# Decoder block: matmul groups of the out-projection issued one tile ahead of its norm, and the final norm issued inside the FFN-down loop

## The chip, the cores and the metric

The kernel runs on one Trainium2 chip, on all 8 of its cores. Each core takes one of the 8 sequences of the batch and computes the whole block for it; the cores do not talk to each other. The metric is the device time in microseconds of the slowest core. Engines are named as in the profile: PE does matmuls, PEld its weight loads, DVE and ACT work on vectors, POOL and SP mostly start transfers (ACT can start them too). Every engine works through its own instructions in the order in which they are written; a wait for a semaphore holds up all that is behind it on that engine.

## The reference

Only the second half of the block is touched by the change. With `merged` the gated sum of a retention branch and a block-sparse attention branch (2048 positions x 2048 channels per core, D_FF = 5632):

```
x  = x + merged @ w_out[l]
h2 = rmsnorm(x, ffn_norm_w[l])                      # x * rsqrt(mean(x*x) + eps) * w
up = causal_dwconv(h2 @ w_ffn_up[l], conv_w[l], conv_b[l])
a, b = jnp.split(up, 2, axis=-1)
x  = x + (silu(a) * b) @ w_ffn_down[l]
return rmsnorm(x, final_norm_w)
```

## The kernel before

A small framework (`fw`) records which semaphore each buffer's last write and last reads will raise, and puts the waits ahead of the instruction that needs them. There is no scheduler: each engine's order is the order of the Python code. `fw.op` issues an instruction, `fw.dma` a transfer from the named engine (line 133 for all of them). `partial=True` on a write means that it waits for the buffer's readers, but not for its other writers. `fw.barrier()` makes every engine wait for all that has been issued.

The sequence is cut into 16 tiles of 128 positions (t = 0 to 15). The stages that matter here, each closed by a barrier:

**Out-projection** (`p5`, lines 895 to 953). `w_out` stands in on-chip memory (`o_wout`, 16 transfers from POOL). For each tile t: `loads5(t + 1)` starts on SP the loads of the next tile's merged activations (`o_mgt`, 512 KB, 2 buffers) and of its rows of x (`o_xb`, 1024 KB, 2 buffers). Four groups of 16 matmuls, one for each 512 output columns, go to banks 0 to 3 of PSUM (64 matmuls, `mm`, line 406). After each group DVE adds the result into `o_xb` (line 933). SP then writes the tile to DRAM (`X2`, `scr_x<-o_xb`). `rms_tile` (lines 352 to 358) squares and sums the row on ACT, takes a root on ACT and a reciprocal on DVE; DVE scales the row into `o_xn` (line 938; the only buffer of that name, which the squaring also uses as scratch). PE transposes it in 16 steps (line 946), and ACT copies the transposed halves into `h2T` (line 949). Only then come the next tile's matmuls.

**FFN up** (`p6`): 5632 matmuls on `h2T`, conv and gate; its result goes to DRAM as `GT` (`scr_gt`).

**FFN down** (`p7`, lines 1034 to 1074). Four passes q = 0 to 3, each over 512 output columns, each over all 16 tiles: 64 steps k. The pass's weights `d_wd` (44 pieces of 128 KB after conversion) come from POOL one pass ahead. In step k SP first starts the loads of step k + 2: the tile of `GT` (`d_gtt`, 1408 KB, 3 buffers) and a quarter of the tile of X2 (`d_x2q`, 256 KB). PE does 44 matmuls into one of 8 banks, DVE adds X2 to them (line 1069) into `d_x3q` (2 buffers), and SP writes that 256 KB to DRAM (`X3`, `scr_x<-d_x3q`).

**Final norm** (`p8`, lines 1077 to 1104), after the barrier: the weight row spread over 128 partitions is loaded (`e_wbc`, 1024 KB), and for each tile SP loads a whole row tile of X3 (`e_x3t`, 1024 KB, 2 buffers, one tile ahead), ACT squares, sums and takes the root, DVE the reciprocal and the scaled row into `e_ot` (line 1099, 2 buffers), and SP writes `out`.

Of the kernel before, what the change touches and what calls it, by code (L numbers as in the profile page):

```python
# [242 lines left out]
def build_nc(stage=99, debug=False):  # L243
# [42 lines left out]
    with ExitStack() as top:  # L286
# [609 lines left out]
        with ExitStack() as p5:  # L896
            wout = fw.sb(p5, "o_wout", [128, KC, D], BF16)
            bWo = [fw.buf("o_wout")] * KC
            for kc in range(KC):
# [20 lines left out]
            NT5 = NT if stage >= 5 else 0  # L920
            if NT5:
                loads5(0)
            for t in range(NT5):
                s_ = t % 2
                if t + 1 < NT5:
                    loads5(t + 1)
                x2t, b_x2t = xb5[s_], bXb5[s_]
                for cg in range(4):
                    bi = next_bank(0, 4)
                    for kc in range(KC):  # L930
                        mm(PS[bi][:, :], mgt[s_][:, kc * 128:(kc + 1) * 128], wout[:, kc, cg * 512:(cg + 1) * 512],
                           kc == 0, kc == KC - 1, [bMgt[s_], bWo[kc]], bPS[bi], kc == KC - 1, kc > 0)
                    fw.op("dve", lambda e, cg=cg, bi=bi: e.tensor_tensor(
                        out=x2t[:, cg * 512:(cg + 1) * 512], in0=PS[bi][:, :], in1=x2t[:, cg * 512:(cg + 1) * 512],
                        op=ALU.add), reads=[bPS[bi], b_x2t], writes=[b_x2t])
                fw.dma("sp", X2[t * 128:(t + 1) * 128, :], x2t[:], reads=[b_x2t], writes=[b_X2p[s_]], partial=True)
                rms_tile("p5", x2t[:], b_x2t, ss5, sd5, rstd5, t, bSt5[t], xn5, b_xn5)
                fw.op("dve", lambda e, t=t: e.scalar_tensor_tensor(  # L938
                    out=xn5[:], in0=x2t[:], scalar=rstd5[:, t:t + 1], in1=wbc2[:], op0=ALU.mult, op1=ALU.mult),
                    reads=[b_x2t, bSt5[t], b_wbc2], writes=[b_xn5])  # L940
                ba, bb = (4, 5) if s_ == 0 else (6, 7)
                for half, bi in ((0, ba), (1, bb)):
                    pv = PS[bi][:].bitcast(BF16)
                    for c8 in range(8):
                        c = half * 8 + c8
                        fw.op("pe", lambda e, c=c, c8=c8, pv=pv: e.transpose(
                            pv[:, c8 * 128:(c8 + 1) * 128], xn5[:, c * 128:(c + 1) * 128], ident[:]),
                            reads=[b_xn5, b_const], writes=[bPS[bi]], signal=(c8 == 7), partial=(c8 > 0))
                    fw.op("act", lambda e, half=half, pv=pv, t=t: e.activation(
                        out=h2T[:, half * 8:(half + 1) * 8, t * 128:(t + 1) * 128],  # L950
                        in_=pv.rearrange("p (c n) -> p c n", n=128), func=AF.Copy),
                        reads=[bPS[bi]], writes=[bH2[t // 4]], partial=True)
            fw.barrier()

        if debug and stage == 5:
# [74 lines left out]
            fw.wait_buf("sp", b_d6)  # L1030
            return nc, dram, dbg

        b_X3 = fw.bufs_n("scr_x3", 2)
        with ExitStack() as p7:
            wd = [fw.sb(p7, f"d_wd{i}", [128, NFF, 512], BF16) for i in range(2)]
            bWd = [[fw.buf(f"d_wd{i}_")] * NFF for i in range(2)]
# [37 lines left out]
            fw.barrier()

        b_out = fw.bufs_n("out", 2)
        with ExitStack() as p8:
            wbc3 = fw.sb(p8, "e_wbc", [128, D], F32)
            b_wbc3 = fw.buf("e_wbc")
            fw.dma("sp", wbc3[:], fin_nw.partition_broadcast(128), writes=[b_wbc3])  # L1080
            x3t = [fw.sb(p8, f"e_x3t{i}", [128, D], F32) for i in range(2)]
            bX3t = fw.bufs_n("e_x3t", 2)
            ot = [fw.sb(p8, f"e_ot{i}", [128, D], F32) for i in range(2)]
            bOt = fw.bufs_n("e_ot", 2)
            junk8 = fw.sb(p8, "e_junk", [128, D], BF16)
            b_junk8 = fw.buf("e_junk")
            ss8 = fw.sb(p8, "e_ss", [128, NT], F32)
            sd8 = fw.sb(p8, "e_sd", [128, NT], F32)
            rstd8 = fw.sb(p8, "e_rstd", [128, NT], F32)
            bSt8 = fw.bufs_n("e_st", NT)  # L1090
            NT8 = NT if stage >= 8 else 0
            if NT8:
                fw.dma("sp", x3t[0][:], X3[0:128, :], reads=b_X3, writes=[bX3t[0]])
            for t in range(NT8):
                s_ = t % 2
                if t + 1 < NT8:
                    fw.dma("sp", x3t[1 - s_][:], X3[(t + 1) * 128:(t + 2) * 128, :], reads=b_X3, writes=[bX3t[1 - s_]])
                rms_tile("p8", x3t[s_][:], bX3t[s_], ss8, sd8, rstd8, t, bSt8[t], junk8, b_junk8)
                fw.op("dve", lambda e, s_=s_, t=t: e.scalar_tensor_tensor(
                    out=ot[s_][:], in0=x3t[s_][:], scalar=rstd8[:, t:t + 1], in1=wbc3[:], op0=ALU.mult, op1=ALU.mult),  # L1100
                    reads=[bX3t[s_], bSt8[t], b_wbc3], writes=[bOt[s_]])
                fw.dma("sp", out[t * 128:(t + 1) * 128, :], ot[s_][:], reads=[bOt[s_]], writes=[b_out[s_]], partial=True)
            fw.wait_buf("sp", b_out[0])
            fw.wait_buf("sp", b_out[1])
# [38 lines left out]
```

How the kernel before makes its waits and increments, by code:

```python
    def _wait(self, e, tok):  # L76
        sem, val = tok
        k = id(sem)
        if e.waited.get(k, 0) >= val:
            return
        e.eng.wait_ge(sem, val)
        e.waited[k] = val
        e.nwaits += 1
# [28 lines left out]
    def op(self, en, fn, reads=(), writes=(), signal=True, partial=False):  # L112
        e = self.E[en]
        self._deps(e, reads, writes, partial)
        inst = fn(e.eng)
        e.ninst += 1
        if signal:
            e.seq += 1
            inst.then_inc(e.sem, 1)
            tok = (e.sem, e.seq)
        else:
            tok = (e.sem, e.seq + 1)
        self._record(tok, reads, writes, partial)
        return inst
# [1 line left out]
    def dma(self, qn, out, in_, reads=(), writes=(), partial=False, **kw):  # L126
        e = self.E[qn]
        (dst,) = writes
        self._deps(e, reads, writes, partial)
        if dst.dsem is None:
            dst.dsem = self.stack.enter_context(self.nc.semaphore("dsem_" + dst.name))
            self.nsem += 1
        inst = e.eng.dma_start(out=out, in_=in_, **kw)
        dst.dcount += 1
        inst.then_inc(dst.dsem, 16)
        tok = (dst.dsem, 16 * dst.dcount)
        e.ninst += 1
        self._record(tok, reads, writes, partial)
        return inst
```

## Time and profile before

| | us |
|---|---|
| time before, median of 2 runs (5011.36 to 5044.41) | 5027.89 |
| profiled execution: its time | 5019.7 |
| its span, slowest core (core 0) | 5018.2 |
| spans of the other seven cores | 4971.2 to 4999.4 |
| out-projection, first matmul to the last add | 2580.2 to 2956.9 |
| FFN up, first matmul to the last of its vector work | 2976.7 to 4203.5 |
| wait for the first weights of FFN down | to 4268.1 |
| FFN down, first matmul to the last add | 4268.1 to 4894.1 |
| final norm, barrier to the end of the span | 4896.7 to 5018.2 |

Times are microseconds from the start of the span. In a timeline a row gives the start, the duration, the engine (SPq is SP starting a transfer), the line, the operation, what it writes and reads by the program's names without buffer numbers (so `scr_x` is X2 or X3), how many are merged in the row, and in brackets how long the engine had been idle and what released it. "Landing" of a transfer is counted from its issue.

### The profile page before, as it was taken

Reading aid. Unit: us, or ns where it says so; the run is one execution under the profiler, and the core shown is the slowest. Engines: PE = TensorE matmul, PEld = TensorE weight load, DVE = VectorE, ACT = ScalarE, POOL = GpSimd, SP = SyncE. Lnnn points to the kernel's source line nnn. Section 1 sums busy time; section 2 is a strip of 40 time slices with the busy share of each in tenths; the row PEclk is TensorE's granted clock in tenths of the full one; section 3 lists DMA queues with packets and bytes.
Section 4 is the critical chain, followed back from the end, with each engine's and each line's share of the span. In section 5 each row is a group of like instructions: output and inputs, shape, how many; then the busy total and the mean of one; then the engine's idle time right before and its main releaser. Section 6 shows DMA issues by size and latency. Waiting matters only on the chain.

```text
span 5018.2 us, 49851 instructions; the slowest of 8 cores (4971.2 to 5018.2 us)
## 1 busy us (share of the span) xinstructions
PE 4091.1 (82%) x18974; PEld 1864.6 (37%) x19336; DVE 1511.9 (30%) x1431; ACT 1186.7 (24%) x1778; POOL 333.7 (7%) x404
## 2 busy tenths in 40 slices
PE   1688788859877939999937779999999994999990
PEld 1333333324333414444413334444444441444440
DVE  2344333323453332111112224444444442000003
ACT  4122323322122111111101124444444442000003
POOL 0100000000000000001000000000000003011000
PEclk9989999979999969999968889999999997999995
DMA  3621200034212044444363355444444435899977
GB/s 135 78 28 22 25 13 9 9 60 44 34 26 26 9 101 51 51 51 51 38 146 105 105 99 61 56 59 55 59 57 57 59 43 103 216 223 233 240 186 278
DMA packets 600105, 414.22 MB, mean 83 GB/s; under 512 B 530048, under 2 KB 553088, under 8 KB 580096
## 3 DMA queue, kind: packets, MB, share of 16 engines
q0 software_dynamic: 426240, 132.15, 25.8%
q1 hardware_dynamic: 173632, 278.87, 18.7%
q8 instruction: 158, 2.59, 0.2%
q14 instruction: 75, 0.61, 0.0%
HBM read 448.71 MB, written 90.18 MB: 107 GB/s over the span
## 4 chain that ended last, share of the span: by engine, by line
PE 73%; DVE 10%; DMA 7%; ACT 5%; issue 3%; another core or an unknown queue 1%; POOL 0%; SPq 0%; DVEq 0%; ACTq 0%; POOLq 0%
PE ps L406 36%; PE ps L345 27%; PE ps L690 8%; DVE m_rec L576 2%; DMA wring<-w_in 1%; DMA m_rp<-m_rr 1%; DMA e_x3t<-scr_x 1%; DMA d_gtt<-scr_gt 1%; DVE r_nrm L805 1%; DVE r_W L770 1%; ACT r_Wb L773 1%; DVE p_xn L379 1%; DVE o_xn L938 1%; DMA d_wd<-w_ffn_down 1%
## 5 line engine op out<-in xcount | busy, mean ns | idle before, releaser
L345 PE MATMUL ps<-h2T,wring 128*128 128x512 bf16 x5519 | 1212.2, 380 | 18.4 <-DMA wring<-w_ffn_up 12.4
L345 PEld LDWEIGHTS ps<-h2T,wring 128*128 128x128 bf16 x5632 | 551.6, 98 | 678.7 <-issue 15.9
L406 PE MATMUL ps<-d_wd,d_gtt 128*128 128x512 bf16 x2760 | 612.6, 382 | 85.7 <-DMA d_wd<-w_ffn_down 73.3
L1008 DVE SCALAR_TENSOR_TENSOR f_y<-f_u,f_convw,f_y 128x2048 f32<-128x2048 f32 x176 | 413.9, 2352 | 714.9 <-ACT f_y L1001 705.4
L690 PE MATMUL ps<-hT,wring 128*128 128x512 bf16 x2008 | 464.1, 392 | 76.5 <-DMA wring<-w_in 31.7
L406 PE MATMUL ps<-hT,wring 128*128 128x512 bf16 x2006 | 451.7, 380 | 73.2 <-DMA wring<-w_in 71.0
L406 PEld LDWEIGHTS ps<-d_wd,d_gtt 128*128 128x128 bf16 x2816 | 276.3, 98 | 422.0 <-issue 95.8
L345 PE MATMUL ps<-hT,wring 128*128 128x512 bf16 x1504 | 346.2, 390 | 41.8 <-DVE m_rr L477 22.5
L998 ACT ACTIVATE f_u<-ps 128x512 f32<-128x512 f32 x352 | 210.6, 598 | 706.4 <-PE ps L345 706.4
L690 PEld LDWEIGHTS ps<-hT,wring 128*128 128x128 bf16 x2048 | 204.9, 100 | 336.2 <-issue 110.8
L406 PEld LDWEIGHTS ps<-hT,wring 128*128 128x128 bf16 x2048 | 200.8, 98 | 314.7 <-issue 74.4
L406 PE MATMUL ps<-o_wout,o_mgt 128*128 128x512 bf16 x1000 | 250.4, 414 | 69.9 <-DMA o_wout<-w_out 67.3
L1001 ACT ACTIVATE f_y<-ps,f_convb,f_convw 128x512 f32<-128x512 f32 x352 | 272.0, 773 | 0.0
L868 DVE TENSOR_TENSOR g_tt<-ps,g_sg 128x512 f32<-128x512 f32 x128 | 88.5, 692 | 566.5 <-PE ps L406 515.1
L565 ACT ACTIVATE m_E<-ps 128x512 bf16<-128x512 f32 x320 | 190.8, 597 | 279.3 <-PE ps L406 279.3
L133 POOL DMA_DIRECT2D wring<-w_in x88 | 100.7, 1150 | 2282.2 <-PE ps L406 534.4
L1069 DVE TENSOR_TENSOR d_x3q<-ps,d_x2q 128x512 f32<-128x512 f32 x64 | 44.3, 692 | 646.3 <-PE ps L406 646.3
L345 PEld LDWEIGHTS ps<-hT,wring 128*128 128x128 bf16 x1536 | 152.8, 100 | 231.8 <-issue 62.9
L576 DVE RECIPROCAL m_rec<-ps 128x512 f32<-128x512 f32 x32 | 107.5, 3358 | 393.0 <-PE ps L406 393.0
L406 PE MATMUL ps<-m_E,m_vtok 128*128 128x512 bf16 x320 | 134.7, 421 | 106.4 <-DVE m_oout L577 96.9
L352 ACT ACTIVATE e_junk<-e_x3t 128x2048 bf16<-128x2048 f32 x16 | 30.6, 1910 | 773.8 <-DMA e_x3t<-scr_x 773.8
L865 ACT ACTIVATE g_sg<-ps 128x512 f32<-128x512 f32 x128 | 76.4, 597 | 579.1 <-PE ps L406 579.1
(118 smaller groups left out, 2967.6 us busy)
## 6 DMA issues: line engine op xcount, KB each, us to landing
d_gtt<-scr_gt SPq DMA_DIRECT2D x64, 1408.0 KB, 11.6
wring<-w_in POOLq DMA_DIRECT2D x88, 512.0 KB, 7.1
wring<-w_ffn_up POOLq DMA_DIRECT2D x88, 512.0 KB, 6.6
scr_gt<-f_g SPq DMA_DIRECT2D x44, 512.0 KB, 3.8
d_wd<-w_ffn_down POOLq DMA_DIRECT2D x176, 128.0 KB, 38.9
p_xt<-x SPq DMA_DIRECT2D x16, 1024.0 KB, 5.9
o_xb<-x SPq DMA_DIRECT2D x16, 1024.0 KB, 5.2
scr_x<-o_xb SPq DMA_DIRECT2D x16, 1024.0 KB, 5.4
```

The lines of the kernel that those rows point to most:

```text
L133: inst = e.eng.dma_start(out=out, in_=in_, **kw)
L345: fw.op("pe", lambda e, kc=kc, bi=bi, j=j: e.matmul(PS[bi][:, :], wt[:, kc, :], aT[:, kc, j * 512:(j + 1) * 512], start=(kc == 0), stop=(k ...
L379: fw.op("dve", lambda e, s=s, t=t: e.scalar_tensor_tensor(out=xn[s][:], in0=xt[s][:], scalar=rstd[:, t:t + 1], in1=wbc[:], op0=ALU.mult, o ...
L406: fw.op("pe", lambda e: e.matmul(out_ap, lhsT, rhs, start=start, stop=stop), reads=reads, writes=[wbuf], signal=signal, partial=partial)
L565: fw.op("act", lambda e: e.activation(out=Es[p % 3][:], in_=PS[sbk][:, :], func=AF.Exp, scale=SCALE), reads=[bPS[sbk]], writes=[bE[p % 3]])
L576: fw.op("dve", lambda e: e.reciprocal(rec[:], PS[7][:, :]), reads=[bPS[7]], writes=[b_rec])
L690: fw.op("pe", lambda e, kc=kc, bi=bi, j=j, wt=wt: e.matmul(PS[bi][:, :], wt[:, kc, :], hT[:, kc, j * 512:(j + 1) * 512], start=(kc == 0), ...
L865: fw.op("act", lambda e, i=i: e.activation(out=sg[k2 + i][:], in_=PS[base + i][:, :], func=AF.Sigmoid), reads=[bPS[base + i]], writes=[bSg ...
L868: fw.op("dve", lambda e, i=i: e.tensor_tensor(out=tt_[k2 + i][:], in0=PS[base + 2 + i][:, :], in1=sg[k2 + i][:], op=ALU.mult), reads=[bPS[ ...
L998: fw.op("act", lambda e: e.activation(out=u_[:, 2 + j * 512: 2 + (j + 1) * 512], in_=ps[:, :], func=AF.Copy), reads=[bps], writes=[bu_], p ...
L1001: fw.op("act", lambda e: e.activation(out=y_[:, j * 512:(j + 1) * 512], in_=ps[:, :], func=AF.Identity, scale=convw[:, 2 * 88 + chn: 2 * 8 ...
L1008: fw.op("dve", lambda e, u_=u_, y_=y_, tap=tap, sh_=sh_, chn=chn: e.scalar_tensor_tensor(out=y_[:], in0=u_[:, 2 - sh_: 2 - sh_ + S], scala ...
```

## The change

In the out-projection the tile's work is split into two functions: `mmgroup5(t)` holds the matmuls, the adds and the write of X2; `norm5(t)` holds the norm, the transposes and the copies. The loop issues `mmgroup5(t + 1)` ahead of `norm5(t)`. Both tiles 0 and 1 are loaded ahead of the loop; `loads5(t + 2)` comes after `norm5(t)`. Numbers of buffers stay.

In FFN down the stage for the final norm is gone. Its buffers are allocated beside those of FFN down (without `e_ot`; the scaled row is written over `e_x3t`), `e_wbc` is loaded at the head of the stage, and the last pass (q = 3) calls `final8(t)` after each tile's write of X3. Both transfers of `final8` start from ACT. `b_X3` has 4 entries now, of which the last pass writes to the last two; `final8` names all four as read.

```
             NT5 = NT if stage >= 5 else 0
-            if NT5:
-                loads5(0)
-            for t in range(NT5):
+
+            def mmgroup5(t):
                 s_ = t % 2
-                if t + 1 < NT5:
-                    loads5(t + 1)
                 x2t, b_x2t = xb5[s_], bXb5[s_]
...
                 fw.dma("sp", X2[t * 128:(t + 1) * 128, :], x2t[:], reads=[b_x2t], writes=[b_X2p[s_]], partial=True)
+
+            def norm5(t):
+                s_ = t % 2
+                x2t, b_x2t = xb5[s_], bXb5[s_]
                 rms_tile("p5", x2t[:], b_x2t, ss5, sd5, rstd5, t, bSt5[t], xn5, b_xn5)
...
+            if NT5:
+                loads5(0)
+                loads5(1)
+                mmgroup5(0)
+            for t in range(NT5):
+                if t + 1 < NT5:
+                    mmgroup5(t + 1)
+                norm5(t)
+                if t + 2 < NT5:
+                    loads5(t + 2)
             fw.barrier()
...
-        b_X3 = fw.bufs_n("scr_x3", 2)
+        b_X3 = fw.bufs_n("scr_x3", 4)
+        b_out = fw.bufs_n("out", 2)
...
+            def final8(t):
+                s_ = t % 2
+                fw.dma("act", x3t[s_][:], X3[t * 128:(t + 1) * 128, :], reads=b_X3, writes=[bX3t[s_]])
+                rms_tile("p8", x3t[s_][:], bX3t[s_], ss8, sd8, rstd8, t, bSt8[t], junk8, b_junk8)
+                fw.op("dve", lambda e: e.scalar_tensor_tensor(
+                    out=x3t[s_][:], in0=x3t[s_][:], scalar=rstd8[:, t:t + 1], in1=wbc3[:], op0=ALU.mult, op1=ALU.mult),
+                    reads=[bX3t[s_], bSt8[t], b_wbc3], writes=[bX3t[s_]])
+                fw.dma("act", out[t * 128:(t + 1) * 128, :], x3t[s_][:], reads=[bX3t[s_]], writes=[b_out[s_]], partial=True)
             if seq7:
+                fw.dma("sp", wbc3[:], fin_nw.partition_broadcast(128), writes=[b_wbc3])
                 load_wd(0)
...
+                xb_ = b_X3[(2 if q == 3 else 0) + s_]
                 fw.dma("sp", X3[t * 128:(t + 1) * 128, q * 512:(q + 1) * 512], x3q[s_][:], reads=[bX3q[s_]],
-                       writes=[b_X3[s_]], partial=True)
-            fw.barrier()
...
+                       writes=[xb_], partial=True)
+                if q == 3:
+                    final8(t)
```

The order of the instructions shows three places. First SP, at the start of the out-projection; `scr_x<-o_xb` is the write of X2. Before:

```order
L133 DMA o_mgt<-scr_mg 128x2048
L133 DMA o_xb<-x 128x2048
L133 DMA o_mgt<-scr_mg 128x2048
L133 DMA o_xb<-x 128x2048
L133 DMA scr_x<-o_xb 128x2048
L133 DMA o_mgt<-scr_mg 128x2048
L133 DMA o_xb<-x 128x2048
```

and after:

```order
L133 DMA o_mgt<-scr_mg 128x2048
L133 DMA o_xb<-x 128x2048
L133 DMA o_mgt<-scr_mg 128x2048
L133 DMA o_xb<-x 128x2048
L133 DMA scr_x<-o_xb 128x2048 x2
L133 DMA o_mgt<-scr_mg 128x2048
L133 DMA o_xb<-x 128x2048
```

Before, the loads of tile 2 stand behind the write of tile 0; now they stand behind the writes of tiles 0 and 1, and so it goes on for each later tile.

Second DVE in the out-projection of the changed kernel, from its first row on (L930 are the adds, L939 the scaled row; before, each four adds were followed by the reciprocal and the scaled row of the same tile):

```order
L930 TENSOR_TENSOR o_xb<-ps,o_xb 128x512 x8
L358 RECIPROCAL o_rstd<-o_sd 128x1
L939 SCALAR_TENSOR_TENSOR o_xn<-o_xb,o_rstd,o_wbc 128x2048
L930 TENSOR_TENSOR o_xb<-ps,o_xb 128x512 x4
L358 RECIPROCAL o_rstd<-o_sd 128x1
L939 SCALAR_TENSOR_TENSOR o_xn<-o_xb,o_rstd,o_wbc 128x2048
```

The reciprocal and the scaled row of tile t have moved behind the four adds of tile t + 1.

Third the last pass of FFN down in the changed kernel, DVE and then ACT (L1101 is the add that was L1069, L1082 the scaled row of the final norm). Before, DVE had its 64 adds in a row, and ACT nothing until the barrier:

```order
L1101 TENSOR_TENSOR d_x3q<-ps,d_x2q 128x512
L358 RECIPROCAL e_rstd<-e_sd 128x1
L1082 SCALAR_TENSOR_TENSOR e_x3t<-e_x3t,e_rstd,e_wbc 128x2048
L1101 TENSOR_TENSOR d_x3q<-ps,d_x2q 128x512
L358 RECIPROCAL e_rstd<-e_sd 128x1
L1082 SCALAR_TENSOR_TENSOR e_x3t<-e_x3t,e_rstd,e_wbc 128x2048
```

```order
L133 DMA e_x3t<-scr_x 128x2048
L352 ACTIVATE e_junk,e_ss<-e_x3t 128x2048
L355 ACTIVATE e_sd<-e_ss,epst 128x1
L133 DMA out<-e_x3t 128x2048
L133 DMA e_x3t<-scr_x 128x2048
L352 ACTIVATE e_junk,e_ss<-e_x3t 128x2048
```

Between two adds DVE now has the reciprocal and the scaled row of the earlier tile, and ACT has the load of a tile behind the store of the one before it.

## Rows read from the trace of the kernel before

**Rows 1.** Windows: length, busy us by engine, granted clock, DMA share, GB/s.
```profile
2580.00:2980.00 400.00, 282.15 (x1264) 134.45 (x1289) 84.65 (x100) 69.05 (x81) 9.15 (x8) 0.84 0.33 101
4208.00:4268.00 60.00, 0.00 (x0) 0.00 (x0) 0.00 (x0) 0.00 (x0) 46.57 (x88) 0.50 1.06 195
4742.00:4880.00 138.00, 137.31 (x628) 62.57 (x640) 9.81 (x15) 0.00 (x0) 0.00 (x0) 1.00 0.78 205
4897.00:5018.00 121.00, 0.00 (x0) 0.00 (x0) 40.16 (x32) 38.03 (x49) 0.00 (x0) 0.50 0.80 286
```

**Rows 2.** Waits of PE: who waited for whom, us, times, longest.
```profile
PE ps L946 <- DVE o_xn L938: 102.6, 16, 7.6
```

**Rows 3.** Timeline, one tile of the out-projection.
```profile
2669.50 0.69 DVE L933 TENSOR_TENSOR o_xb<-ps,o_xb 128x512 f32<-128x512 f32 x1 [2.76 <-PE ps L406]
2670.27 0.32 SPq L133 DMA_DIRECT2D scr_x<-o_xb  x1
...
2670.75 0.32 SPq L133 DMA_DIRECT2D o_mgt<-scr_mg  x1
...
2673.05 2.35 DVE L938 SCALAR_TENSOR_TENSOR o_xn<-o_xb,o_rstd,o_wbc 128x2048 bf16<-128x2048 f32 x1
...
2675.65 1.86 PE L946 MATMUL ps<-ident,o_xn 128*128 128x128 bf16 x16 [6.33 <-DVE o_xn L938]
...
2677.31 15.89 PE L406 MATMUL ps<-o_wout,o_mgt 128*128 128x512 bf16 x63
...
2693.38 0.69 DVE L933 TENSOR_TENSOR o_xb<-ps,o_xb 128x512 f32<-128x512 f32 x1 [2.76 <-PE ps L406]
```

**Rows 4.** Windows within that tile, columns as in rows 1.
```profile
2674.40:2681.10 6.70, 5.45 (x25) 3.02 (x26) 0.99 (x1) 1.94 (x2) 0.00 (x0) 0.50 0.65 230
2681.20:2693.30 12.10, 11.95 (x55) 5.26 (x54) 2.08 (x3) 0.00 (x0) 0.00 (x0) 1.00 0.00 0
```

**Rows 5.** Timeline of PE at a shorter pause, in the attention stage.
```profile
417.19 0.38 PE L406 MATMUL ps<-m_E,m_vtok 128*128 128x512 bf16 x1 [4.04 <-DVE m_oout L577]
...
418.81 0.63 PE L406 MATMUL ps<-m_qT,m_kT 128*128 128x512 bf16 x1
```

**Rows 6.** Transfers issued between 2580 and 2960: count, KB each, median landing.
```profile
o_xb<-x SPq DMA_DIRECT2D x14, 1024.0 KB, 5.2
o_mgt<-scr_mg SPq DMA_DIRECT2D x14, 512.0 KB, 5.7
```

**Rows 7.** Timeline, last adds of the first and of the last tile, out-projection.
```profile
2597.02 0.69 DVE L933 TENSOR_TENSOR o_xb<-ps,o_xb 128x512 f32<-128x512 f32 x1 [2.76 <-PE ps L406]
...
2956.22 0.69 DVE L933 TENSOR_TENSOR o_xb<-ps,o_xb 128x512 f32<-128x512 f32 x1 [2.76 <-PE ps L406]
...
2963.48 1.94 ACT L949 ACTIVATE h2T<-ps 128x1024 bf16<-128x1024 bf16 x2 [4.08 <-PE ps L946]
```

**Rows 8.** Timeline, add of the first, second and last tile of the last pass.
```profile
4750.93 0.69 DVE L1069 TENSOR_TENSOR d_x3q<-ps,d_x2q 128x512 f32<-128x512 f32 x1 [8.80 <-PE ps L406]
...
4760.43 0.69 DVE L1069 TENSOR_TENSOR d_x3q<-ps,d_x2q 128x512 f32<-128x512 f32 x1 [8.81 <-PE ps L406]
...
4893.38 0.69 DVE L1069 TENSOR_TENSOR d_x3q<-ps,d_x2q 128x512 f32<-128x512 f32 x1 [8.80 <-PE ps L406]
```

**Rows 9.** Last pass: its `d_gtt` loads, then landings of its `d_x3q` writes.
```profile
d_gtt<-scr_gt SPq DMA_DIRECT2D x14, 1408.0 KB, 8.8
...
DMA to landing us min/median/max: 3.3/3.9/4.3
```

**Rows 10.** Timeline, one tile of the final norm.
```profile
4956.50 0.32 SPq L133 DMA_DIRECT2D e_x3t<-scr_x  x1
...
4963.59 1.91 ACT L352 ACTIVATE e_junk<-e_x3t 128x2048 bf16<-128x2048 f32 x1 [2.88 <-DMA e_x3t<-scr_x]
...
4966.42 2.35 DVE L1099 SCALAR_TENSOR_TENSOR e_ot<-e_x3t,e_rstd,e_wbc 128x2048 f32<-128x2048 f32 x1 [0.17 <-DVE e_rstd L358]
...
4968.84 0.34 SPq L133 DMA_DIRECT2D out<-e_ot  x1
```

**Rows 11.** Tile `e_x3t`: landing of its 16 loads, all of the final norm.
```profile
DMA to landing us min/median/max: 6.8/7.1/12.9
```

**Rows 12.** Page, transfers of the whole program: count, KB each, median landing.
```profile
out<-e_ot SPq DMA_DIRECT2D x16, 1024.0 KB, 5.1
```

More of the change, by code:

```diff
@@ L936, in build_nc @@
                 fw.dma("sp", X2[t * 128:(t + 1) * 128, :], x2t[:], reads=[b_x2t], writes=[b_X2p[s_]], partial=True)
+            def norm5(t):
+                s_ = t % 2
+                x2t, b_x2t = xb5[s_], bXb5[s_]
                 rms_tile("p5", x2t[:], b_x2t, ss5, sd5, rstd5, t, bSt5[t], xn5, b_xn5)
-                fw.op("dve", lambda e, t=t: e.scalar_tensor_tensor(
+                fw.op("dve", lambda e: e.scalar_tensor_tensor(
                     out=xn5[:], in0=x2t[:], scalar=rstd5[:, t:t + 1], in1=wbc2[:], op0=ALU.mult, op1=ALU.mult),
@@ L948, in build_nc @@
                             reads=[b_xn5, b_const], writes=[bPS[bi]], signal=(c8 == 7), partial=(c8 > 0))
-                    fw.op("act", lambda e, half=half, pv=pv, t=t: e.activation(
+                    fw.op("act", lambda e, half=half, pv=pv: e.activation(
                         out=h2T[:, half * 8:(half + 1) * 8, t * 128:(t + 1) * 128],
@@ L1042, in build_nc @@
             bX3q = fw.bufs_n("d_x3q", 2)
+            wbc3 = fw.sb(p7, "e_wbc", [128, D], F32)
+            b_wbc3 = fw.buf("e_wbc")
+            x3t = [fw.sb(p7, f"e_x3t{i}", [128, D], F32) for i in range(2)]
+            bX3t = fw.bufs_n("e_x3t", 2)
+            junk8 = fw.sb(p7, "e_junk", [128, D], BF16)
+            b_junk8 = fw.buf("e_junk")
+            ss8 = fw.sb(p7, "e_ss", [128, NT], F32)
+            sd8 = fw.sb(p7, "e_sd", [128, NT], F32)
+            rstd8 = fw.sb(p7, "e_rstd", [128, NT], F32)
+            bSt8 = fw.bufs_n("e_st", NT)
             def load_wd(q):
@@ L1054, in loads7 @@
                        writes=[bX2q[k % 3]])
+            def final8(t):
+                s_ = t % 2
+                fw.dma("act", x3t[s_][:], X3[t * 128:(t + 1) * 128, :], reads=b_X3, writes=[bX3t[s_]])
+                rms_tile("p8", x3t[s_][:], bX3t[s_], ss8, sd8, rstd8, t, bSt8[t], junk8, b_junk8)
+                fw.op("dve", lambda e: e.scalar_tensor_tensor(
+                    out=x3t[s_][:], in0=x3t[s_][:], scalar=rstd8[:, t:t + 1], in1=wbc3[:], op0=ALU.mult, op1=ALU.mult),
+                    reads=[bX3t[s_], bSt8[t], b_wbc3], writes=[bX3t[s_]])
+                fw.dma("act", out[t * 128:(t + 1) * 128, :], x3t[s_][:], reads=[bX3t[s_]], writes=[b_out[s_]], partial=True)
             if seq7:
+                fw.dma("sp", wbc3[:], fin_nw.partition_broadcast(128), writes=[b_wbc3])
                 load_wd(0)
@@ L1071, in build_nc @@
                       reads=[bPS[bi], bX2q[s3]], writes=[bX3q[s_]])
+                xb_ = b_X3[(2 if q == 3 else 0) + s_]
                 fw.dma("sp", X3[t * 128:(t + 1) * 128, q * 512:(q + 1) * 512], x3q[s_][:], reads=[bX3q[s_]],
-                       writes=[b_X3[s_]], partial=True)
-            fw.barrier()
[L1076 to L1104, printed above, removed]
+                       writes=[xb_], partial=True)
+                if q == 3:
+                    final8(t)
+            if seq7:
+                fw.wait_buf("sp", b_out[0])
+                fw.wait_buf("sp", b_out[1])
             fw.barrier()
```

## The prediction

> **What bounds the kernel now.** I read the windows by stage first, because the change touches two places whose limits differ [rows 1]. In the out-projection PE is busy for 282 of 400 us at a mean granted clock of 0.84. In the last pass of FFN down PE is busy for 137.3 of 138 us at full clock, with the DMA engines at a share of 0.78; in the final norm PE does nothing for 121 us while DMA is at 0.80, DVE and ACT at a third each. Next the waits of PE: 102.6 us in 16 waits go to the scaled row `o_xn` [rows 2]. The timeline of one tile shows why: last add at 2669.50, scaled row at 2673.05, transposes at 2675.65, next matmul group at 2677.31, last add again at 2693.38 [rows 3]. The period is 23.88 us. Of it 7.81 lie between the add and the next group. The other 16.07 are the group: its adds stand 3.455 apart at full clock (2.76 idle and 0.69 busy in the first and last row), so four sub-groups take 13.82, and 0.3 is the drain; the 1.9 left is the half clock. The windows say so: 0.50 (the 1.2 GHz level) from 2674.4 to 2681.1, after PE's pause of 6.3 us, and 1.00 from then on [rows 4].
>
> On paper the change can win the 7.8 us of 15 tiles here, and most of the 121 us of the final norm. I follow each queue to see what of this arrives.
>
> **Out-projection: the stall moves from the norm to a load.** SP works in order. The load of `o_mgt` for tile t + 2 now stands behind the write of X2 of tile t + 1, which waits for the last add of group t + 1. Group t + 2 is the next matmul group on PE. So the load that used to have a whole group to hide behind is issued just before it is needed. Call the start of the last add A. SP issues the write at A + 0.77 and the load at A + 1.25 [rows 3], it lands 5.7 later [rows 6]: group t + 2 starts at A + 6.95, where it was A + 7.81. The norm of tile t is not hidden either: on DVE its reciprocal and scaled row stand behind the adds of group t + 1. They start at about A + 0.75 and end at A + 3.3, the transposes run from A + 3.5 to A + 5.4 and fall into the wait for the load. The load of `o_xb` is issued when the scaled row is done, A + 3.4, lands at A + 8.6 [rows 6], and is first needed by an add at A + 10.4: hidden by 1.8 us.
>
> The period without a half clock is 6.95 + 13.82 + 0.31 = 21.1. PE pauses twice, 3.6 us ahead of the transposes and 1.5 behind them. A single pause of 4.04 is enough in this trace to bring matmuls of 0.63 instead of 0.38 us about a microsecond later [rows 5], so I count on the half clock. Its cost is unknown. Bounds: 0 (clock stays up), and 3.4, half of the 6.7 us stretch of [rows 4] if all of it falls on the group. Before, 1.9 was paid because the transposes, which ran just ahead of the group, took up part of the stretch; now a pause stands between, so I take 2.8, nearer to the upper bound: period 23.9, no better than before. The stage: the first group's last add stays at 2597.02 [rows 7]; group 1 follows at once, 2610.8; 14 periods of 23.9 end at 2945.4, against 2956.2: -10.8. The tail grows. Before, the copies start 7.3 after the last add, some 6.5 after the squaring starts [rows 7]. Now the transposes and copies of tile 14 come first, and the squaring of tile 15 waits for them, since it writes `o_xn`: the copies of tile 14 end at about A + 6.5, then squaring, root, scaled row and transposes take 6.5 as before, so the copies of tile 15 start at A + 13.0: +5.7. **Sum: -5** (bounds -45 without a half clock, +3 with 3.4).
>
> **Head of FFN down.** `e_wbc` (1024 KB) now goes ahead of the weights, in a window where the DMA share is 1.06 [rows 1]. At the 286 to 195 GB/s of those rows it takes 3.7 to 5.4 us; some of it overlaps the start of the queue. **+3** (0 to 5.4).
>
> **Last pass of FFN down: one chain.** `final8(t)` makes a ring out of four queues. DVE adds tile t; SP writes X3, which takes w to land; ACT waits for that and loads the tile, r to land; ACT squares, DVE scales; and the add of tile t + 1 stands behind this on DVE. ACT too has the store of t ahead of the load of t + 1. Nothing runs two tiles deep. PE is not in the ring: its group takes 9.5 [rows 8], and it runs ahead by two `d_gtt` buffers, so even half-clock groups there are hidden. The period is
>
> p = 0.77 (add to write) + w + 0.05 + r + 5.18 (4963.59 to 4968.77) + 0.1 = 6.1 + w + r [rows 10].
>
> For w I take 3.9, the median of this pass (3.3 to 4.3) [rows 9]. For r the final norm shows 6.8 to 12.9, median 7.1, with one 1024 KB store in flight [rows 11]. Here the neighbour is the `d_gtt` load of 1408 KB, issued right behind the write of X3, whose own landing in this pass is 8.8 [rows 9]. I take 8.2, between the two rows and nearer to the second: p = 18.2, against 9.5 before. The end: first add of the pass at 4750.93 [rows 8], 16 periods = 291.2, the last store 5.1 [rows 12]; the last two tiles have no `d_gtt` load beside them (w and r shorter by 1.5 and 1.1 each: -5.2), and ACT loads its table once more (+1.3). Together 292.4, against 5018.2 - 4750.93 = 267.3: **+25**. So the 125 us behind the last add are removed, and the pass is stretched from 142.5 to about 273 between its first and last add. The ring breaks even at p = 16.6.
>
> On r the notes say more. The Trainium skill, "DMA: Bandwidth & Descriptors", section "Queues, rings and completion order": the queues of SP and ACT are separate rings on the same 16 engines, served in turn packet by packet. By this rule the load from ACT need not wait for all of `d_gtt`, but shares with it and gains nothing from having its own queue. With r as the plain 7.1 of [rows 11] the sum would be 5025; with 8.8, the landing of the neighbour it shares with, 5053. No row before shows ACT's queue in use.
>
> **Sum.** 5018.2 - 5 + 3 + 25 = 5041.2 of span; the execution's time is 1.5 above its span: **5043** against its own 5019.7, +0.5%. The median shown (5027.89) is 8 above that execution, its two runs 33 apart; the number may shift by as much.
>
> **Rivals.**
> (a) *Both pipelines work.* For it: the code is written so, and PE would have only 13.8 + 1.9 a tile. Then the out-projection falls to a period of 15.7, -126 with the first group and +6 of tail. Against it: the order on SP and DVE above. Even then the pass could not stay at 9.5 a tile: its transfers take 0.78 x 9.5 = 7.4 us of all engines, those of the final norm 0.80 x 121 / 16 = 6.1 [rows 1], together 13.5: 202.5 from the first add of the pass to the last, and 21.2 behind it (0.8 + w 3.3 + r 6.8 + 5.2 + 5.1). 4750.9 + 223.7 - 120 + 3 + 1.5: about 4860.
> (b) *The clock stays up in the out-projection.* The two pauses are each shorter than 4.04. -45 in place of -5: 5003.
> (c) *A lighter ring.* w 3.3 and r 6.8, the least of [rows 9, 11]: p = 16.2, 5011; for it, the DMA engines rest while ACT and DVE work.
> (d) *A heavier ring, slower by over 2%.* 1024 KB stored, 256 written, 1664 and 1024 loaded all fall between one scaled row and the next load's landing; at the 286 GB/s of [rows 1] these 4.06 MB take 14.2 us, p about 20 already; with r = 12.9, the largest of [rows 11], and w = 4.3, p = 23.3 and the time 5125. It decides from p = 23.0 on.
>
> **How the numbers follow.** The forecast (two rings, half clock, p from 16.6 to 21) 0.60; (b) 0.12; (c) 0.13; (a) 0.05; (d) with p over 21, 0.10, of which 0.07 lies beyond 2%. The range must take in (b), (c) and the milder part of (d): (b) and (c) together give 4971, which I cut a little, p = 22 with +3 in the out-projection gives 5112. Range 4980 to 5110. Faster by over 2% (about what a measurement of this kernel can tell from no change) is (a) alone: 0.05. Slower by over 2%: 0.07. Within: 0.88.
>
> **What would show it.** Out-projection: PE's wait for `o_xn` falls to some 3.6 us a tile and a new one, of some 1.5 us, for `o_mgt<-scr_mg` appears; last adds 23 to 24 apart, granted clock about 0.84 still. Last pass: adds 18 apart, DVE waiting for the root of ACT, ACT for `e_x3t<-scr_x` and for the write of X3, PE for `d_gtt`; the end some 25 us after the last add. I am wrong if PE finds `o_mgt` landed, if the granted clock is near 1.00 in the out-projection, or if the adds of the last pass stand closer than 16 or further than 21 apart.

## The result

The changed kernel takes 1.0087 times the time of the kernel before, 95% interval 1.0047 to 1.0128: slower by 0.9%, some 44 us. The forecast was +0.5% and 4980 to 5110 us. Many executions of this program, of either kernel, are disturbed by up to 14%, the changed kernel's median of 15 (5284.5 us) among them; the ratio leaves those out. The fastest run took 5035.67 us, of the kernel before 5002.8.

The profiled execution took 5075.06 us, on its slowest core (core 3) 5073.6 us of span. Windows of this core: the out-projection, one tile of it in two parts, and the last pass with the final norm. The columns are those of [rows 1]:

```profile
2588.00:2962.00 374.00, 283.81 (x1264) 129.15 (x1264) 80.59 (x94) 65.19 (x79) 0.00 (x0) 0.81 0.29 104
...
2656.10:2666.20 10.10, 10.10 (x48) 4.46 (x46) 2.08 (x3) 0.00 (x0) 0.00 (x0) 1.00 0.00 0
2669.80:2679.90 10.10, 7.17 (x31) 3.63 (x32) 0.00 (x0) 4.12 (x5) 0.00 (x0) 0.55 0.55 187
4752.00:5053.00 301.00, 169.96 (x661) 69.70 (x658) 46.10 (x45) 35.74 (x46) 0.00 (x0) 0.76 0.60 188
```

The out-projection has kept its half clock (0.81 over the stage, against 0.84 in [rows 1]). The last pass, which was PE's at 0.99 of the time, now has PE busy for 170 of 301 us, and the DMA share is no higher than 0.60.

The waits of PE (who waited for whom, us in total, times, longest):

```profile
PE ps L406 <- DMA d_gtt<-scr_gt: 113.6, 20, 9.8
...
PE ps L947 <- DVE o_xn L939: 61.1, 16, 6.4
PE ps L406 <- DMA o_mgt<-scr_mg: 31.5, 14, 2.7
```

The wait for the scaled row has fallen from the 102.6 us of [rows 2] to 61.1, and 31.5 us for the load of `o_mgt` are new. The wait for `d_gtt` is new too; it is not a cause. PE waits because SP starts those loads behind a write of X3 that comes late.

One tile of the out-projection, to be laid beside [rows 3]:

```profile
2666.57 0.69 DVE L930 TENSOR_TENSOR o_xb<-ps,o_xb 128x512 f32<-128x512 f32 x1 [2.76 <-PE ps L406]
...
2667.34 0.32 SPq L133 DMA_DIRECT2D scr_x<-o_xb  x1
2667.44 2.35 DVE L939 SCALAR_TENSOR_TENSOR o_xn<-o_xb,o_rstd,o_wbc 128x2048 bf16<-128x2048 f32 x1
2667.82 0.32 SPq L133 DMA_DIRECT2D o_mgt<-scr_mg  x1
...
2670.04 1.86 PE L947 MATMUL ps<-ident,o_xn 128*128 128x128 bf16 x16 [3.65 <-DVE o_xn L939]
...
2674.60 16.10 PE L406 MATMUL ps<-o_wout,o_mgt 128*128 128x512 bf16 x64 [2.69 <-DMA o_mgt<-scr_mg]
...
2690.88 0.69 DVE L930 TENSOR_TENSOR o_xb<-ps,o_xb 128x512 f32<-128x512 f32 x1 [2.76 <-PE ps L406]
```

Two pauses instead of one, and the second ends with a landing. And one turn of the ring in the last pass (the ring is the chain write of X3, load of the tile, norm, next add; w is the time from the issue of the write to the load that waits for its landing, r the time from the issue of the load to the squaring that waits for it):

```profile
4857.10 0.68 DVE L1101 TENSOR_TENSOR d_x3q<-ps,d_x2q 128x512 f32<-128x512 f32 x1
4857.26 0.34 ACTq L133 DMA_DIRECT2D out<-e_x3t  x1
4857.91 0.32 SPq L133 DMA_DIRECT2D scr_x<-d_x3q  x1
4858.38 1.15 SPq L133 DMA_DIRECT2D d_gtt<-scr_gt  x1
...
4865.46 0.33 ACTq L133 DMA_DIRECT2D e_x3t<-scr_x  x1
...
4872.73 1.91 ACT L352 ACTIVATE e_junk<-e_x3t 128x2048 bf16<-128x2048 f32 x1 [18.27 <-DMA e_x3t<-scr_x]
...
4875.49 2.35 DVE L1082 SCALAR_TENSOR_TENSOR e_x3t<-e_x3t,e_rstd,e_wbc 128x2048 f32<-128x2048 f32 x1
4877.76 0.68 DVE L1101 TENSOR_TENSOR d_x3q<-ps,d_x2q 128x512 f32<-128x512 f32 x1
```

From add to add 20.66 us. The write of X3 goes out at 4857.91, and ACT can start the load only at 4865.46, 7.55 later (w); the load takes 7.27 (r). Two windows, from the write to the squaring and from there to the next add:

```profile
4857.91:4872.73 14.82, 6.64 (x23) 2.46 (x22) 0.00 (x0) 0.00 (x0) 0.00 (x0) 0.69 0.91 275
4872.73:4877.76 5.03, 5.03 (x22) 2.19 (x21) 2.43 (x3) 2.29 (x3) 0.00 (x0) 0.90 0.00 0
```

So the 0.60 of the pass is a mean of two states: the DMA engines are nearly full (0.91) while the ring waits for them, and stand still (0.00) while ACT and DVE compute. In one row each, for the tile `d_x3q` in the last pass: its 16 adds, and the landings of its writes.

```profile
L1101 DVE TENSOR_TENSOR d_x3q<-ps,d_x2q x16: 682/684/692, 4752.4 to 5053.6; 128x512 f32<-128x512 f32 x16
...
DMA to landing us min/median/max: 3.2/7.5/8.5
```

(5053.6 - 4752.4) / 15 = 20.1 us a tile, against 9.5 in [rows 8]; and the writes land in 7.5, against the 3.9 of [rows 9].

### The profile page after: what moved, and what is told of

The parts are those of the page before. It is cut to its first block, busy times and chain, and to the rows that moved or that the text cites. A ratio compares the mean times of both kernels' runs of the same rounds, so it can differ in the third digit from the quotient of the medians.

```text
span 5073.6 us, 50206 instructions; the slowest of 8 cores (5001.4 to 5073.6 us)
## 1 busy us (share of the span) xinstructions
PE 4156.9 (82%) x19336; PEld 1870.7 (37%) x19336; DVE 1509.0 (30%) x1431; ACT 1184.9 (23%) x1778; POOL 333.7 (7%) x404
## 3 DMA queue, kind: packets, MB, share of 16 engines
q1 hardware_dynamic: 169024, 245.32, 16.5%
## 4 chain that ended last, share of the span: by engine, by line
PE 71%; DMA 12%; DVE 8%; ACT 4%; issue 3%; POOL 1%; SPq 0%; DVEq 0%; ACTq 0%; POOLq 0%
PE ps L406 34%; PE ps L345 29%; PE ps L690 8%; DMA e_x3t<-scr_x 2%; DMA scr_x<-d_x3q 2%; DVE m_rec L576 2%; DMA o_mgt<-scr_mg 2%; DMA wring<-w_in 1%; DMA d_gtt<-scr_gt 1%; DMA m_rp<-m_rr 1%; DVE r_nrm L805 1%; DMA o_wout<-w_out 1%; DMA d_wd<-w_ffn_down 1%; DVE r_W L770 1%; ACT r_Wb L773 1%
## 5 line engine op out<-in xcount | busy, mean ns | idle before, releaser
L406 PE MATMUL ps<-d_wd,d_gtt 128*128 128x512 bf16 x2816 | 638.5, 390 | 193.3 <-DMA d_gtt<-scr_gt 113.6
L690 PE MATMUL ps<-hT,wring 128*128 128x512 bf16 x2048 | 463.2, 390 | 77.9 <-DMA wring<-w_in 34.5
L406 PE MATMUL ps<-hT,wring 128*128 128x512 bf16 x2048 | 455.3, 381 | 68.2 <-DMA wring<-w_in 68.2
L345 PE MATMUL ps<-hT,wring 128*128 128x512 bf16 x1536 | 360.6, 400 | 38.9 <-DVE m_rr L477 19.5
L1101 DVE TENSOR_TENSOR d_x3q<-ps,d_x2q 128x512 f32<-128x512 f32 x64 | 44.1, 690 | 516.9 <-PE ps L406 516.9
```

The source lines that it names most:

```text
L345: fw.op("pe", lambda e, kc=kc, bi=bi, j=j: e.matmul(PS[bi][:, :], wt[:, kc, :], aT[:, kc, j * 512:(j + 1) * 512], start=(kc == 0), stop=(k ...
L406: fw.op("pe", lambda e: e.matmul(out_ap, lhsT, rhs, start=start, stop=stop), reads=reads, writes=[wbuf], signal=signal, partial=partial)
L690: fw.op("pe", lambda e, kc=kc, bi=bi, j=j, wt=wt: e.matmul(PS[bi][:, :], wt[:, kc, :], hT[:, kc, j * 512:(j + 1) * 512], start=(kc == 0), ...
```

## The experiments

### Each half of the change alone

Two kernels: the kernel before with the new loop of the out-projection only, and the kernel before with `final8` in the last pass only (no other edit; the diffs are the two halves of the diff above).

> The kernel before with only the new order of the out-projection; the final norm stays a stage of its own. Theory (the load of o_mgt, issued behind the last add of the group before, takes the place of the norm as PE's wait): last adds of neighbouring tiles stand 23.9 us apart as in the profile of the changed kernel, the stage is about 11 us shorter up to the last add and its tail 6 longer, time within 0.3% of before. Rival (the overlap works and the loss of the whole change comes from the last pass being even worse): period under 18 us, time 80 or more below before.

Measured: 0.9994 of before (0.9981 to 1.0007). First and last add of the stage stand 357.2 to 358.7 us apart on the eight cores, against 368.2 to 369.5 before.

> The kernel before with only the final norm moved into the last pass of FFN down. Theory (all of the change's loss is here): adds of the last pass 20 us apart, the pass and what follows 320 us instead of 267, time about 50 us (1%) above before. Rival (part of the loss is from the out-projection): under 25 us above before.

Measured: 1.0135 of before (1.0111 to 1.0159). The profile of its slowest core, the tile `d_x3q` in the last pass:

```profile
L1090 DVE TENSOR_TENSOR d_x3q<-ps,d_x2q x16: 681/683/691, 4754.1 to 5066.1; 128x512 f32<-128x512 f32 x16
```

20.8 us a tile, and 332 us from the first of these adds to the end of the span (5086.1), where 320 was expected. So the out-projection's new order is worth nothing that can be measured, and all of the loss is in the last pass. (Its 1.35% is more than the 0.87% of both together; the intervals overlap, 1.0111 to 1.0128, and the first half alone was no gain, so I draw nothing from the difference.)

### The out-projection: an earlier load, then no pause

First the load of `o_mgt` alone is moved:

```
             for t in range(NT5):
+                if t + 2 < NT5:
+                    loadm5(t + 2)        # the o_mgt half of loads5
                 if t + 1 < NT5:
                     mmgroup5(t + 1)
                 norm5(t)
                 if t + 2 < NT5:
-                    loads5(t + 2)
+                    loadx5(t + 2)        # the o_xb half
```

> The changed kernel, but the load of o_mgt for tile t+2 is issued ahead of the matmul group of tile t+1 (it only has to wait for group t), the load of o_xb stays where it is. Theory: PE's wait for o_mgt (31.5 us in 14) disappears, the pause of 3.65 us ahead of the transposes stays and still brings the half clock, so the period falls from 23.9 to 20.5 to 22 us and the time by 27 to 48 us against the changed kernel. Rival (the half clock takes back what the shorter pause gives, since the period was 23.89 both before and after): period stays 23.9.

Measured: 1.0029 of before (0.9986 to 1.0073). That is 0.6% under the changed kernel, but the two intervals overlap (the other starts at 1.0047), so the time alone does not show the gain; the profile does. No wait of PE for `o_mgt` is left in it. First and last add of the stage on core 0, then on core 2:

```profile
L932 DVE TENSOR_TENSOR o_xb<-ps,o_xb x64: 690/692/692, 2595.5 to 2922.6; 128x512 f32<-128x512 f32 x64
```

```profile
L932 DVE TENSOR_TENSOR o_xb<-ps,o_xb x64: 690/691/693, 2563.8 to 2866.7; 128x512 f32<-128x512 f32 x64
```

327 and 303 us, against 358.5 in the changed kernel; less 24.2 for the first two groups and divided by 14, periods of 21.6 and 19.9 us. The windows of core 0 up to 2760 us, from there on, and inside one of its later groups; then of core 2 over the stage, and inside a group:

```profile
2606.00:2760.00 154.00, 125.89 (x623) 58.78 (x621) 41.32 (x49) 32.43 (x39) 0.00 (x0) 0.94 0.40 133
2760.00:2922.00 162.00, 139.15 (x559) 61.92 (x560) 33.86 (x40) 28.86 (x35) 0.00 (x0) 0.74 0.33 108
2842.50:2851.00 8.50, 8.24 (x32) 3.19 (x30) 1.47 (x3) 0.00 (x0) 0.00 (x0) 0.81 0.00 0
```

```profile
2575.00:2866.00 291.00, 238.38 (x1156) 112.04 (x1178) 74.67 (x87) 61.28 (x74) 0.00 (x0) 0.93 0.39 130
2737.00:2745.50 8.50, 8.45 (x40) 3.83 (x40) 2.08 (x3) 0.05 (x1) 0.00 (x0) 1.00 0.20 61
```

The 21.6 is a mean of two things. Up to 2760 us core 0 has the tiles of core 2, mostly 20.2 us long and a few 18.5. After that its tiles take 23.9, and the granted clock is 0.81 even in the middle of a group, where core 2 shows 1.00. Core 1 turns at the same moment; the other six cores do not, and their stages take 302 to 303 us. The pause is 3.65 us all along, so it is not what makes core 0 slower in the second half, and the number to compare is 19.9, a little under the 20.5 to 22 that were expected. The rival, which had the clock take everything back, has fallen. A pause of 3.65 us costs about 1.7 us in a tile of 20.2 and nothing in a tile of 18.5.

Then the pause ahead of the transposes is taken away too:

```
                 for cg in range(4):
+                    if prev is not None and cg == 1:
+                        norm5v(prev)     # square, root, reciprocal, scaled row of the tile before
+                    if prev is not None and cg == 3:
+                        norm5t(prev)     # its transposes and copies
...
```

> As the kernel with the early o_mgt load, and the norm of tile t is issued inside the group of tile t+1: its reciprocal and scaled row behind the first of the four adds, its transposes ahead of the fourth sub-group of matmuls. Theory: PE has no pause, the granted clock stays at 1.00 in the stage, period 13.82 for the matmuls and about 1 for 16 transposes at full clock, 14.8 us; the stage is 125 us shorter than in the changed kernel. Rival (the load of o_xb, which now waits for the scaled row, comes too late for the first add): the period stays above 17 us with DVE waiting for o_xb.

Measured: 0.9915 of before (0.9894 to 0.9937). The forecast's mechanism came half (the granted clock is 0.99 from 2606 to 2840 us on the slowest core, core 3), its rival the other half. Adds of the stage and the waits in it, slowest core:

```profile
L936 DVE TENSOR_TENSOR o_xb<-ps,o_xb x64: 681/691/692, 2583.1 to 2843.9; 128x512 f32<-128x512 f32 x64
```

```profile
DVE o_xb L936 <- DMA o_xb<-x: 109.7, 14, 9.0
...
PE ps L955 <- DVE o_xn L945: 32.3, 15, 6.3
```

The stage is 98 us shorter than in the changed kernel, a period of 16.9, not 14.8. The load of `o_xb` still stands on SP behind the write of X2, and is now what DVE waits for, 7.8 us a tile; of PE's wait for the scaled row 32.3 us are left.

### The last pass: what makes a turn of the ring 20 us

Four kernels on one chip: the changed kernel again, and three edits of it.

> The changed kernel again, as the base of the three last-pass experiments on the same chip. Period of the last pass 20.1 us, of which the write of X3 takes 7.5 to land and the load of e_x3t 7.3; 0.5 to 1.3% above before.

Measured: its slowest core at 5076.0 us of span in the profiled execution (5077.41), as in the first profile (5073.6), and 20.7 and 20.2 us a tile on cores 4 and 5, 18.4 to 18.8 on the others. Another execution took 5041.96, so single times of this kernel lie 35 us apart, and the two edits below that have no ratio are judged by their periods.

**Cut the ring.** Load one tile later, norm two tiles later, same transfers (in the last step of the loop what is left of the last two tiles follows):

```
                 if q == 3:
-                    final8(t)
+                    if t >= 1:
+                        load8(t - 1)     # of the last pass's X3 buffers reads only that tile's
+                    if t >= 2:
+                        final8(t - 2)    # norm and store, without the load
...
```

> The changed kernel, but in the last pass the load of e_x3t is issued one tile after the write of X3 it depends on, and the norm of a tile two tiles after its add, so that no tile waits for the round trip of the one before; the same transfers on the same queues. Theory (a ring of latencies made the period; with it cut, the DMA engines set it: 4.06 MB a tile at 286 GB/s is 14.2 us, or 13.5 by shares): period 13.5 to 14.5 instead of 20.1, time 75 to 100 us below the changed kernel. Rival (DMA throughput was the bound all along): period stays above 18.

Measured: 0.9891 of before (0.9832 to 0.9949), 2% under the changed kernel. Adds of the last pass on the slowest core, and its window:

```profile
L1104 DVE TENSOR_TENSOR d_x3q<-ps,d_x2q x16: 681/684/692, 4767.8 to 4951.9; 128x512 f32<-128x512 f32 x16
```

```profile
4760.00:4930.00 170.00, 151.06 (x651) 65.25 (x649) 35.22 (x35) 26.55 (x34) 0.00 (x0) 0.94 0.92 294
```

12.3 us a tile with the same bytes, and the DMA share is 0.92 where it was 0.60. The ring was the bound, not the transfers. They are the next one: even cut, the pass does not come down to the 9.5 of before, as rival (a) had it (13.5; 12.3 was measured, less also because only 14 of the 16 tiles load `d_gtt` in the last pass [rows 9]).

**Take away the neighbour on SP.** `d_gtt` is not loaded in the last pass, so its matmuls multiply old data, and the output's last quarter before the norm is not the reference's.

```
+                if k < 50:
                     fw.dma("sp", gtt[k % 3][:], GT[t], reads=b_GT, writes=[bGtt[k % 3]])
```

> The changed kernel without the loads of d_gtt in the last pass (1408 KB a tile; the matmuls read what the buffers still hold, so the last quarter of the row is not the reference's). Theory A (write and load share the engines with all that moves between one scaled row and the next load's landing, 4.06 MB): with 1.44 MB fewer, w + r falls from 14.4 to about 9.5 and the period from 20.1 to about 15.5. Theory B (w of 7.5 comes from the store of out alone, issued 0.65 us ahead of the write of X3 on ACT's queue): w stays near 7, period above 18.

Measured, in one execution: slowest core 5003.8 us, period 16.5 there and 15.4 to 16.3 on the other seven. One turn, and its window from the write to the squaring:

```profile
4869.30 0.32 SPq L133 DMA_DIRECT2D scr_x<-d_x3q  x1
...
4873.80 0.33 ACTq L133 DMA_DIRECT2D e_x3t<-scr_x  x1
4879.74 1.91 ACT L352 ACTIVATE e_junk<-e_x3t 128x2048 bf16<-128x2048 f32 x1 [13.90 <-DMA e_x3t<-scr_x]
```

```profile
4869.30:4879.74 10.44, 8.72 (x41) 3.74 (x39) 0.00 (x0) 0.00 (x0) 0.00 (x0) 1.00 0.75 251
```

w is 4.5 and r 5.9 here (4.4 and 4.9 on most cores). Both fall, and their sum of 10.4 (9.4 on most cores) is near the 9.5 of theory A. With theory B w would have stayed near 7.

**Take the store out of the way of the write.** On ACT, the store of tile t goes behind the load of tile t + 1:

```
                 fw.dma("act", x3t[s_][:], X3[t * 128:(t + 1) * 128, :], reads=b_X3, writes=[bX3t[s_]])
+                if t > 0:
+                    store8(t - 1)        # the store to out, no longer at the end of final8
...
```

> The changed kernel, but on ACT the store of tile t is issued behind the load of tile t+1 instead of ahead of it, so that nothing but the loads of d_gtt and d_x2q runs beside the write of X3. Theory A (bytes count): w falls to 3 to 4, r rises to 9 to 11, since d_gtt is then served beside the load, and the period falls only by the store's share, to 17.5 to 19. Theory B (the store alone made w long): w falls to 3 to 4, r stays 7.3, period 16.5.

Measured, in one execution: slowest core 5043.1 us, 33 below the changed kernel's profiled execution on the same chip, which is within the 35 us between that kernel's own two. Its adds, one turn, and the window from its write to its squaring:

```profile
L1106 DVE TENSOR_TENSOR d_x3q<-ps,d_x2q x16: 682/684/693, 4753.8 to 5023.3; 128x512 f32<-128x512 f32 x16
```

```profile
4865.60 0.32 SPq L133 DMA_DIRECT2D scr_x<-d_x3q  x1
...
4869.14 0.33 ACTq L133 DMA_DIRECT2D e_x3t<-scr_x  x1
...
4877.50 1.91 ACT L352 ACTIVATE e_junk<-e_x3t 128x2048 bf16<-128x2048 f32 x1 [15.35 <-DMA e_x3t<-scr_x]
```

```profile
4865.60:4877.50 11.90, 6.94 (x25) 2.58 (x23) 0.00 (x0) 0.00 (x1) 0.00 (x0) 0.78 0.91 317
```

18.0 us a tile, w 3.5, r 8.4. With no store ahead of it the write of X3 lands as in the pass of before, and the load pays part of it back: the period is within theory A's 17.5 to 19, r lies between the theories (9 to 11 and 7.3). On the eight cores the period is 17.6 to 18.2, where it was 18.4 to 20.7: moving the store wins 2 us a tile on the slowest core and less than 1 on the faster ones.

### Both stages mended

In the out-projection the edit stands beside the norm inside the group, as in the kernel without a pause:

```
...
+                if prev is not None and t + 1 < NT5:
+                    loadx5(t + 1)                       # now ahead of the write of X2
...
+                if q == 3:
+                    fw.op("dve", lambda e, s_=s_, s3=s3, bi=bi: e.tensor_tensor(out=x3t[s_][:, 1536:2048], in0=PS[bi][:, :],
+                                                                                in1=x2q[s3][:], op=ALU.add),
+                          reads=[bPS[bi], bX2q[s3]], writes=[bX3t[s_]])
+                    final8(t)            # norm and store; columns 0 to 1535 were loaded a tile ahead, from SP
+                    continue
```

> Both stages mended. Out-projection: early load of o_mgt, norm of tile t inside the group of t+1, and the load of o_xb ahead of the write of X2, since in the kernel without a pause DVE waited 109.7 us in 14 for it. Last pass: the add writes the last quarter straight into e_x3t, whose other three quarters are loaded from SP one tile ahead; the write of the last quarter to X3 and its way back are gone. Expected: out-projection period 14.8 us (first to last add 240), granted clock 1.00 there; last pass bound by the DMA engines, 3.54 MB a tile at 286 GB/s or 12.4 us; time 4.5 to 5% below the changed kernel, 3.5 to 4.5% below before. Rival for the last pass: the load of tile t+1 waits for the store of t-1, and this ring, two tiles long, of about 5.9 + 5 + 7 + 1 us, allows 9.5 us, so it does not decide unless the transfers take 1.3 times as long as before.

Measured: 0.9546 of before (0.9506 to 0.9587). The rows are of core 4, whose granted clock is 0.98 in the last pass (core 0 shows 0.81 in the last passes, from 4600 to 4700 us): windows of the out-projection and of the last pass, then first and last add of the latter.

```profile
2585.00:2795.00 210.00, 210.00 (x1152) 102.36 (x1149) 73.33 (x85) 61.24 (x72) 0.00 (x0) 1.00 0.51 171
4570.00:4732.00 162.00, 144.48 (x651) 63.54 (x649) 48.09 (x45) 35.73 (x46) 0.00 (x0) 0.98 0.89 299
```

```profile
L1123 DVE TENSOR_TENSOR e_x3t<-ps,d_x2q x16: 691/692/693, 4570.1 to 4732.5; 128x512 f32<-128x512 f32 x16
```

PE is busy for 210 of 210 us at a granted clock of 1.00 in the out-projection, and the last pass takes 10.8 us a tile with DMA at 0.89. The out-projection takes 231.0 us from first to last add (240 expected), and the 10.8 of the last pass is under the 12.4 expected; in it DVE's add still waits 79.3 us, in 14 waits, for the load of `e_x3t`. What the change was after is there, 4.5% of the time, once nothing waits for a round trip that the same tile has just begun. The two halves of this kernel were not run apart, nor was the load of `o_xb` ahead of the write.

## Why the prediction was right, and where it was off

The time was in the range, and both stages lost their gain in the way forecast: a load in the place of the norm, and a ring. The size of the ring was not right.

**Out-projection: right.** Forecast: last adds 23.9 apart, first pause 3.6, then transposes, then a wait of about 1.5 for `o_mgt`, half clock kept, 11 us won up to the last add. Measured: the adds of the two stages above stand 358.5 us apart against 369.5, -11.0; the pause is 3.65; the wait is 31.5 / 14 = 2.25 where 1.5 was forecast, with landings of 5.5 to 6.6 us (median 5.8) where [rows 6] have 5.7; the windows show 0.55 for 10.1 us of a tile, longer than the 6.7 of [rows 4] and over both pauses. The half clock was the unknown, priced at 2.8 between 0 and 3.4. On the tile shown, with the group starting at 2674.60 and the last add at 2690.88, it cost 16.28 - 14.13 = 2.15, and the group started 8.03 behind the last add, not 6.95. The later start and the smaller half clock nearly cancel (over the stage the period is 23.88), and that the period came out to a tenth is luck. The tail came as forecast: on core 3 the last copies start 12.9 us after the last add (13.0 forecast), where it was 7.3. The ratio of the first half alone, 0.9994 (0.9981 to 1.0007), agrees with a sum of -5 us, and equally with 0.

**Head of FFN down: the sign is likely, the size open.** PE's wait for the first weights is 79.8 us on this core against 73.3. As a mean over the eight cores it is 67.6 before and 71.9 in the changed kernel; of the two halves on one chip, 68.3 in the one without `e_wbc` ahead of the weights and 73.7 in the one with it. That is 4.3 and 5.4 more, where 3 (0 to 5.4) was forecast, but the cores of one kernel spread over 13 to 16 us in the same stretch.

**Last pass: the ring right, one term too small.** Forecast p = 6.1 + w + r = 18.2; on the slowest core 20.1. The 6.1 held (20.66 - 7.55 - 7.27 = 5.84). The load was sized at 8.2 and took 7.3; over the 15 turns w and r are each 7.1 in the mean. The step that failed is w, 3.9, taken from the pass of before as if its surroundings stayed the same: there `d_gtt` was beside the write, but no store. In the change the store of 1024 KB starts 0.65 us ahead of the write on the other queue, and w is 7.5. It takes both neighbours: with the store and no `d_gtt` w is 4.5, with `d_gtt` and the store moved 3.5. The first turn of the ring in the changed kernel, where there is no store yet, says the same:

```profile
4753.15 0.32 SPq L133 DMA_DIRECT2D scr_x<-d_x3q  x1
...
4756.39 0.35 ACTq L133 DMA_DIRECT2D e_x3t<-scr_x  x1
4767.59 1.91 ACT L352 ACTIVATE e_junk<-e_x3t 128x2048 bf16<-128x2048 f32 x1 [570.95 <-DMA e_x3t<-scr_x]
```

Here w is 3.2. (Its r of 11.2, the longest of all 16, is with the whole `d_gtt` load still to come; why it is so much longer than the 8.4 of the kernel with the store moved, no run shows.) In the later turns the bytes of the turn say more than any single landing: 4.06 MB in 7.55 + 7.27 = 14.8 us is 274 GB/s, and without `d_gtt` 2.62 MB in 4.5 + 5.9 = 10.4 us is 251 GB/s, as the windows above show; the final norm had 286 in [rows 1]. The rate is no constant, though: 317 in the turn with the store moved, and on core 4 of the changed kernel, whose turns are shorter,

```profile
4853.91:4866.60 12.69, 6.28 (x23) 2.38 (x22) 0.00 (x0) 0.00 (x0) 0.00 (x0) 0.76 0.88 322
```

Rival (d) had this arithmetic ("p about 20 already", inside the forecast's own band of 16.6 to 21; the tenth I gave (d) was for p over 21), but I priced the ring by landings one at a time, each from a row with other company. In the sum it is 321.2 us from the first add of the pass to the end where 292.4 was forecast: 15 x 1.9. (What stands behind the last add is 19.9 us; the sum had 19.4 there, and the 25 us that the prediction names as a sign do not follow from it.)

The prediction used the rule on the two rings from "DMA: Bandwidth & Descriptors" of the Trainium skill, section "Queues, rings and completion order", by which the load shares the engines with `d_gtt` in turn. The trace agrees: `d_gtt` lands in 10.3 us with the store and the load beside it (8.8 in [rows 9]), and the load in 5.9 without it (7.3 with it). The write of X3 shares with the store from ACT as well (w 7.5 with it, 3.5 without), and to this I had not applied the rule.

**The rivals.** (a), both pipelines work: fell, by the rows above. (b), the clock stays up: fell for the change (0.55 in its tile); in the kernel with the early load it came nearly true (0.93). (c), a lighter ring: fell (p is 18.4 at the least, not 16.2). (d): half true, its byte count but not its 23 us.

## What to carry to other kernels

Moving work one tile ahead in the code does not take it off the path if the load for it is issued behind a store that waits for the tile in between, or if a vector engine has the old tile's norm behind the new tile's adds: write out each queue's order for two tiles, and look for what a tile waits for that it has itself just started. A stage fused into a loop through DRAM becomes a ring of write, landing, load, landing; landings seen in other company do not add up to its period, so count the bytes of a whole turn as well (4.06 MB in 12.7 to 14.8 us here) and add the compute between the transfers. Cut the ring (two tiles deep, or the last piece kept on the chip) before fusing.

## What the runs showed that I had not expected

In the changed kernel the period of the last pass falls into two kinds by core: 20.0 to 20.6 us on cores 0 to 3 and 18.4 to 18.9 on cores 4 to 7; in its second profile 20.7 and 20.2 on cores 4 and 5 alone, and 18.4 to 18.8 on the other six. In the profile of the second half alone it is 20.1 to 20.8 on cores 0, 1, 4 and 5 and 18.4 to 18.9 on the rest: each time the slower cores come in neighbouring pairs. The two kinds differ in w, whose median is 7.3 to 8.3 on the slower cores and 6.0 to 6.7 on the faster ones; r is much the same. The forecast of 18.2 fits the faster kind, but by luck: there too w is 2 us or more over its 3.9, and r (6.3 to 7.3) is 1 to 2 us under its 8.2. The slowest core, which sets the time, is of the other kind. Without the `d_gtt` load the spread is 15.4 to 16.5, with the store moved 17.6 to 18.2. That neighbours disturb each other's transfers would explain it, but no run here tests it, and it stays open.

A pause of 3.65 us does not always cost the same: with the early load the six cores whose clock stays up inside the groups have tiles of 20.2 us and, about one in six, of 18.5, with the same instructions in the same order. The granted clock of 0.81 that cores 0 and 1 of that kernel show from 2760 us on came without any change in the work of these cores; what brings it, no run shows.
